# Gate b projected in two halves of its columns, one of them in front of the first latent; down weights of the plain pairs laid out by output tile

## The chip, the cores and the metric
The kernel runs on all 8 NeuronCores of one Trainium2 chip, in float32. The metric is the device time of the slowest core in microseconds, the median of several runs. The cores exchange nothing: each computes what it needs of the shared parts again and writes the 64 rows of the output that are its own.

## What is computed
One encoder block over T = 528 tokens (16 meta tokens and 512 real ones) of width 1024:

```python
h = h + 0.5 * swiglu(rmsnorm(h, ffn1_norm), ffn1_w_gate, ffn1_w_up, ffn1_w_down)   # d_ff = 2816
xn = rmsnorm(h, mix_norm)
c_q, c_kv, k_r, q_na, k_na, v_na, g_a, g_b = split(xn @ w_in)     # g_a, g_b: 1024 columns each
o_a = mla_mixer(c_q, c_kv, k_r, ...)       # latent attention, 8 heads, dense
o_b = na_mixer(q_na, k_na, v_na, ...)      # 2-D neighbourhood attention, 8 heads
merged = sigmoid(g_a) * (o_a @ w_branch_a) + sigmoid(g_b) * (o_b @ w_branch_b)
h = h + merged @ w_out
h = h + 0.5 * swiglu(rmsnorm(h, ffn2_norm), ffn2_w_gate, ffn2_w_up, ffn2_w_down)
return h[16:]
```

## The kernel before
Stages. The first feed-forward block and the keys and values are computed for all 528 tokens on every core, since every query looks at them; queries, gates, the merge and the second feed-forward block only for the core's own 64 tokens. In the shared part weights stand still in TensorE and tokens stream past in two halves of 264 columns; products there are made of three passes over parts split in a high and a low one (hi x hi, hi x lo, lo x hi), so each weight piece is first split by ScalarE (hi) and VectorE (lo). In the own part the 64 tokens are the stationary operand and weights stream past as they were loaded; the two halves of a weight row go to partitions 0 to 63 and 64 to 127 of one PSUM bank.

The first block goes through 22 tiles of 128 hidden columns in 11 pairs. Pairs 0 and 1 are the plain pairs (PLAIN = 2): jobs g0, u0, g1, u1, g2, u2, g3, u3, then eight down jobs d1.0 to d1.7, one for each output tile m of 128 columns, each summing over the four hidden tiles i = 0 to 3. Pairs 2 to 10 use Strassen-like products, 7 for the gate (a2.1 to a2.7) and 7 for up (b2.1 and so on), for which VectorE makes sums of the raw weights (w_sum, L1741 to L1746) that need both pieces of a pair, g6 and g7 for pair 3. FIRST_UNITS gives TensorE's order for pair 2, with the d1 jobs among it: `d0 d1 d2 d3 a1 a2 d4 a6 a7 a5 d5 d6 d7 a4 a3 b1 b2 b6 b7 b5 b4 b3`. VectorE's order around it is written out: behind add_down(1, 7) come the splits of d4 and d5, take_last(2, "a"), then sum_weights(3, "a"), the split of a3.p0, and take_first(2, "b"), the sum into hid at L1764 for which TensorE's b2.5 waits.

Behind the pairs the order on TensorE is q, hT, ga, ssx, rot, nk, rs, tq, lat0, uq, lat1, nks, lss, nv, uk0 to uk3, uv0, kr, tmq, uv1, uv2, NS, S0, B0, B1, S1, gb, T0, B2, S2, T1, NT, B3, S3, V0 and so on to V3, then bb, baa, ba, the output projection (outa to out), and the second feed-forward block in three chunks: G0, U0, G1, T.0, U1, D0, G2, T.1, U2, D1a, T.2, D1, D2. Here lat0 and lat1 are the two latent tiles of the keys and values (three passes, 48 matmuls each), gb is the projection of gate b by own_projection (8 pieces gb.0 to gb.7 of 128 x 1024, one for each contraction tile), S0 to S3 are scores of head pairs, B0 to B3 their norms spread over partitions, T the transposed probabilities, D the down projection of the second block.

PSUM is kept as four pairs of banks; the number behind a job's name in the list `late` is its pair, and a job waits until the job before it on that pair has been read out. gb uses pair 2, and B2 is the next on it; ScalarE frees it in gate_b_out, which stands behind near_exponents.

Loads. One queue, SyncE's, loads all 192 weight pieces of up to 512 KB in the order of piece_list. Each piece goes to a slot of SBUF. assign_slots takes the pieces in order and gives each the slot that comes free first: a slot is free once the job has passed that its last piece is used until (the third entry of a piece). load(c) then waits on the semaphore of jobs for that value and issues the transfer, and all later loads stand behind it. Job d1.7 is the last user of d0 to d3, so four loads are tied to it. By this rule before: d5 waits for a2.2, g6, g7, u6, u7, d6 and d7 for d1.7; out.0 to out.3 for the four steps of nv, out.4 to out.6 for the end of nv, out.7 for uk3, G0.0 for tmq, G0.1 and G0.4 for uv2, G0.5 for S0, G0.2 for S1, the next eight up to U0.2 for the eight steps of gb, U0.3 for S2.

Of the kernel before, what the change touches and what calls it, by code (L numbers as in the profile page):

```python
# [106 lines left out]
def job_list():  # L107

    jobs = [(n, None) for n in ("g0", "u0", "n1", "g1", "u1")]
    jobs += [(n, None) for n in ("g2", "u2", "g3", "u3")]  # L110
    for j in range(PLAIN, DUOS):
        jobs += [(f"d{j - 1}.{n[1]}" if n[0] == "d" else f"{n[0]}{j}.{n[1]}", None) for n in units(j)]
    jobs += [(f"d{DUOS - 1}.{m}", None) for m in range(DK)]
    late = ("q:0 hT:2 ga:3 ssx:1 rot:2 nk:1 rs:0 tq:3 lat0:0 uq:2 lat1:0 nks:2 lss:0 nv:3 uk0:1 uk1:2 uk2:0 uk3:3 "
# [3 lines left out]
    return jobs + [(n, int(p)) for n, p in (x.split(":") for x in late.split())]  # L118
# [12 lines left out]
def piece_list():  # L131

    pieces = []
    for n in FIRST_SPLITS:
        pieces += [(n, PIECE, f"d{PLAIN - 1}.7" if n[0] == "d" else n)]
    for j in range(PLAIN, DUOS):
        for n, x in (("g", "a"), ("u", "b")):
            pieces += [(f"{n}{2 * j + e}", PIECE, f"{x}{j}.{(2, 4)[e]}") for e in range(2)]
        pieces += [(f"d{i}", PIECE, f"d{j}.7") for i in (2 * j, 2 * j + 1)]
    pieces += [(f"q.{k}", QLORA + HEADS * HD, "q") for k in range(DK)]  # L140
    pieces += [(f"ga.{k}", PIECE, "ga") for k in range(DK)]
    pieces += [(n, PIECE if n != "rot" else DK * 2 * ROPE, n) for n in ("rot", "lat0", "lat1")]
    pieces += [(f"nk.{n}", PIECE, "nk") for n in range(PAIRS)]
    pieces += [(f"nv.{k}", PIECE, "nv") for k in range(DK // 2)]
    pieces += [(f"uq.{k}", HEADS * QK, "uq") for k in range(QL)]
    pieces += [("uk", PIECE, "uk3"), ("uv", PIECE, "uv2")]
    pieces += [(f"gb.{k}", PIECE, "gb") for k in range(DK)]
    pieces += [(f"bb.{k}", PIECE, "bb") for k in range(PAIRS)]
    pieces += [(f"ba.{k}", PIECE, "ba") for k in range(PAIRS)]
    pieces += [(f"out.{k}", PIECE, ("outa", "outb", "out", "out")[k // 2]) for k in range(DK)]  # L150
    for names in (("G0", "U0", "G1", "U1", "D0"), ("G2", "U2", "D1"), ("D2",)):
        for n in names:
            w = CHUNKS[int(n[1])]
            if n[0] == "D":
                pieces += [(f"{n}.{k}", PIECE, "D1a" if n == "D1" and k < w // P else n) for k in range(2 * w // P)]
            else:
                pieces += [(f"{n}.{k}", 2 * w, ("G0a", "G0b", "G0", "G0")[i // 2] if n == "G0" else n)
                           for i, k in enumerate(UP_ORDER)]
    return pieces
# [43 lines left out]
def build(nc, weights, xT, gains, mats, ropek, ropeq, qkgain, bias, mask, out):  # L203
    with ExitStack() as ctx:
# [529 lines left out]
        def _(pe):  # L734
# [55 lines left out]
            def plain_down(m, pairs):  # L790

                b = FIRST_DOWN_BANKS[m]
                for i in range(2 * pairs[0], 2 * pairs[-1] + 2):
                    for n, (hi, right) in enumerate(((True, 0), (True, 1), (False, 0))):
                        w = weight(f"d{i}", m)[0 if hi else 1]
                        for a in range(2):
                            block_ = 2 * (i % 2) + a
                            x = (hid_hi, hid_lo)[right][:, block_, :] if i < 2 else pair1((pair1_hi, pair1_lo)[right], block_)
                            mm = nc.tensor.matmul(banks(b)[:, a, :], w, x, start=i == 0 and n == 0, stop=i == 3 and n == 2)
                return mm  # L800

            def plain_downs_ahead():
                pe.wait_ge(hid_split, 2)
                split_done(pe, "d1")
                for m in range(AHEAD):
                    if m == 1:
                        pe.wait_ge(hid_ready, 3)
                    else:
                        pe.wait_ge(gate_scaled, 3 if m == 0 else 4)
                    plain_down(m, (0,))  # L810

            def down(j, m):

                begin(f"d{j}.{m}")
                if j == PLAIN - 1:
                    if m == 0:
                        pe.wait_ge(hid_split, 2 * PLAIN)
                        split_done(pe, "d3")
                    if FIRST_DOWN_AFTER[m]:
                        pe.wait_ge(h_added, FIRST_DOWN_AFTER[m])  # L820
                    end(plain_down(m, (1,) if m < AHEAD else (0, 1)), JOB_STEPS[f"d{j}.{m}"])
                    return
# [92 lines left out]
            def halves(name, p, k, n, lhs, cols=None, start=True, stop=True):  # L915
# [4 lines left out]
                                          start=start, stop=stop)  # L920
                return mm

            def own_projection(job_name, n, cols=None):
                p = begin(job_name)
                for k in range(DK):
                    if job_name == "q":
                        pe.wait_ge(ev("xg_even" if k % 2 == 0 else "xg_odd"), k // 2 + 1)
                    arrived(pe, f"{job_name}.{k}")
                    lhs = xg[:, k, 0:OWN] if job_name != "gb" else xg_own[:, k, :]
                    end(halves(f"{job_name}.{k}", p, k, n, lhs, cols, k == 0, k == DK - 1))  # L930


# [66 lines left out]
            def latent(name):  # L999
# [5 lines left out]
                                      (xg_hi[:, k, :], xg_lo[:, k, :]), k == 0, k == DK - 1)  # L1005
                end(mm)

            latent("lat0")


# [158 lines left out]
                                                  na_PT[0:rows, x, n, r], start=x == 0, stop=x == 1)  # L1169
                end(mm)  # L1170

            pe.wait_ge(ev("xg_own"), 1)

            keys_up(0)
            keys_up(1)
# [9 lines left out]
            spread_norms(0)  # L1185
            spread_norms(1)
            scores(1)
            own_projection("gb", SPLIT)
            turn_probs(0)
            spread_norms(2)  # L1190
            scores(2)
# [110 lines left out]
        def _(act):  # L1302
# [182 lines left out]
            def latent_squares(t):  # L1485
                released(act, f"lat{t}")
                nc.scalar.activation(lat_sq[:, t, :], lat[:, t, :], square).then_inc(ev("lat_squared"), 1)

            key_split_hi("nv.2")
            latent_squares(0)  # L1490

# [88 lines left out]
                                               accum_out=exp_sum[:, n:n + 1])  # L1580
                ins.then_inc(ev("na_exp_done"), 1)

            def gate_b_out():
                job(act, "gb")
                frees(nc.scalar.activation(gate_b[:], bank(JOB_PAIR["gb"]), copy, scale=own_rstd[:, 0:1]), "gb")

            def near_turned():
                job(act, "NT")
                p = JOB_PAIR["NT"]
# [22 lines left out]
            norms_spread(1)  # L1612
            exponents(0)
            near_exponents()
            gate_b_out()
            exponents(1)
            norms_spread(2)
            turned(0)
# [653 lines left out]
def weight_pieces(a):  # L2272
# [14 lines left out]
    for i in range(FC):  # L2287
        piece[f"g{i}"] = tile(gate[:, P * i:P * i + P])
        piece[f"u{i}"] = tile(up[:, P * i:P * i + P])
        piece[f"d{i}"] = rows(down, i)  # L2290
    w = a["w_in"][0]
    cq, ckv, kr, nq, nk, nv, ga, gb = np.split(w, np.cumsum([QLORA, KVLORA, ROPE, 512, 512, 512, D]), axis=1)
    for k in range(DK):
        piece[f"q.{k}"] = np.concatenate([rows(cq, k), rows(nq, k)], 1)
        piece[f"ga.{k}"], piece[f"gb.{k}"] = rows(ga, k), rows(gb, k)
    piece["rot"] = stacked(np.concatenate([kr, kr[:, SWAP]], 1))
    for t in range(KL):
        piece[f"lat{t}"] = tile(ckv[:, P * t:P * t + P])
# [63 lines left out]
```

## Time and profile before
| | us |
|---|---|
| median of 3 runs | 573.36 (572.95 to 574.03) |
| the profiled execution | 570.84 |
| its span on the slowest core, core 3 | 569.0 |
| spans of the eight cores | 565.3 to 569.0 |
| TensorE busy (span of core 3) | 549.7 (97%) |
| VectorE, ScalarE, GpSimd busy | 380.4, 212.4, 45.3 |
| transfers | 101.99 MB, mean 179 GB/s |

Times inside an execution are counted from the first instruction of the core. A busy share of TensorE of 97% is an average over stages: what a stage is worth is told by what ends its waits. In views by instruction, a row has start, busy time, engine, line, operation, what it writes and reads, its shape and the count merged in it; in brackets stands the idle time of that engine before it and what ended it. A float32 matmul is shown as two entries, as is its weight load. Columns of a table of windows are explained where it stands.

### The profile page before, as it was taken

The numbers are of one execution on the slowest core, as the hardware profiler recorded it, in microseconds if no ns is written. First come the engines' busy times: TensorE is split into PE (matmuls) and PEld (weight loads), VectorE is DVE, ScalarE is ACT, GpSimd is POOL, SyncE is SP. The second block draws the span as 40 slices with busy tenths as digits, with TensorE's granted clock in tenths as the row PEclk, the third lists the DMA queues.
The fourth block names the chain that finished last, engine by engine and source line by source line (L and its number), as shares of the span: only waits on it lengthen the run. The fifth ranks groups of instructions, "written<-read, shape, count | busy, mean of one in ns | idle before, by whom it ended". The sixth has DMA issues, their size and how long they took to land. (4 is left out here: it accounts for less than half of the span.)

```text
span 569.0 us, 9745 instructions; the slowest of 8 cores (565.3 to 569.0 us)
## 1 busy us (share of the span) xinstructions
PE 549.7 (97%) x4099; PEld 469.9 (83%) x4099; DVE 380.4 (67%) x488; ACT 212.4 (37%) x302; POOL 45.3 (8%) x25
## 2 busy tenths in 40 slices
PE   8999999799999999999999999999999999999976
PEld 7999999799999999999999999985987746533321
DVE  4899987797988889797988986572866473200000
ACT  5836523333424434133424432053723657030000
POOL 0024000000000000000000100050183200000000
PEclk8999999799999999999999999999999999999999
DMA  7953114622324241421324231499995879999996
GB/s 213 317 185 102 38 38 134 199 75 60 133 69 149 75 149 42 145 75 55 139 68 149 75 130 36 130 311 322 318 330 191 264 243 330 341 338 313 333 326 229
DMA packets 31211, 101.99 MB, mean 179 GB/s; under 512 B 3648, under 2 KB 5184, under 8 KB 31168
## 3 DMA queue, kind: packets, MB, share of 16 engines
q1 hardware_dynamic: 30480, 100.82, 54.6%
q8 instruction: 32, 0.52, 0.4%
q10 hardware_dynamic: 688, 0.56, 0.3%
q14 instruction: 11, 0.09, 0.1%
HBM read 100.56 MB, written 0.26 MB: 177 GB/s over the span
## 5 line engine op out<-in xcount | busy, mean ns | idle before, releaser
L646 PE MATMUL ps<-xo_hi,slot_lo 128*128 128x264 f32 x288 | 82.1, 285 | 0.0
L646 PE MATMUL ps<-xo_hi,w_op_b 128*128 128x264 f32 x252 | 72.8, 289 | 2.9 <-DVE hid L1764 2.9
L646 PE MATMUL ps<-xo_lo,w_op_b 128*128 128x264 f32 x252 | 73.0, 290 | 0.0
L1731 DVE SCALAR_TENSOR_TENSOR h<-ps,h 128x528 f32<-128x528 f32 x80 | 56.0, 701 | 23.7 <-PE ps L835 17.4
L646 PE MATMUL ps<-xo_lo,w_op_a 128*128 128x264 f32 x252 | 71.6, 284 | 0.0
L646 PE MATMUL ps<-xo_hi,w_op_a 128*128 128x264 f32 x252 | 71.3, 283 | 0.0
L646 PEld LDWEIGHTS ps<-xo_hi,slot_lo 128*128 128x128 f32 x288 | 54.8, 190 | 0.0
L835 PE MATMUL ps<-hid_lo,down_hi 128*128 128x264 f32 x256 | 51.9, 284 | 0.0
L835 PE MATMUL ps<-hid_hi,slot_lo 128*128 128x264 f32 x256 | 51.9, 284 | 0.0
L835 PE MATMUL ps<-hid_hi,down_hi 128*128 128x264 f32 x256 | 51.6, 283 | 0.0
L1338 ACT ACTIVATE hid_hi<-hid 128x528 fp32r<-128x528 f32 x20 | 12.9, 646 | 103.2 <-PE ps L835 75.3
L646 PEld LDWEIGHTS ps<-xo_hi,w_op_b 128*128 128x128 f32 x252 | 48.8, 193 | 3.1 <-DVE hid L1764 3.1
L646 PEld LDWEIGHTS ps<-xo_lo,w_op_b 128*128 128x128 f32 x252 | 48.6, 193 | 0.0
L646 PEld LDWEIGHTS ps<-xo_hi,w_op_a 128*128 128x128 f32 x252 | 47.5, 189 | 0.0
L646 PEld LDWEIGHTS ps<-xo_lo,w_op_a 128*128 128x128 f32 x252 | 47.3, 188 | 0.0
L835 PEld LDWEIGHTS ps<-hid_hi,down_hi 128*128 128x128 f32 x256 | 39.7, 188 | 0.0
L835 PEld LDWEIGHTS ps<-hid_hi,slot_lo 128*128 128x128 f32 x256 | 39.6, 188 | 0.0
L919 PE MATMUL ps<-slot,x_T 128*64 128x512 f32 (+1 forms) x192 | 39.1, 559 | 0.5 <-DVE x_T L2137 0.5
L835 PEld LDWEIGHTS ps<-hid_lo,down_hi 128*128 128x128 f32 x256 | 39.5, 188 | 0.0
L919 PEld LDWEIGHTS ps<-slot,x_T 128*64 128x64 f32 x192 | 13.4, 137 | 22.8 <-issue 22.0
L646 PE MATMUL ps<-xo_hi,w_sum_lo_b 128*128 128x264 f32 x108 | 31.2, 289 | 0.0
L646 PE MATMUL ps<-xo_hi,w_sum_lo_a 128*128 128x264 f32 x108 | 30.7, 284 | 0.0
(336 smaller groups left out, 1191.0 us busy)
## 6 DMA issues: line engine op xcount, KB each, us to landing
slot<-weights SPq DMA_DIRECT2D x162, 512.0 KB, 10.0
slot<-weights SPq DMA_DIRECT2D x19, 384.0 KB, 17.5
slot<-weights SPq DMA_DIRECT2D x8, 448.0 KB, 4.5
h<-xT SPq DMA_DIRECT2D x8, 264.0 KB, 8.0
slot<-weights SPq DMA_DIRECT2D x5, 256.0 KB, 8.2
m_k<-rot ACTq DMA_DIRECT2D x2, 264.0 KB, 11.1
na_bias<-bias SPq DMA_DIRECT2D x1, 416.0 KB, 9.4
out<-merged SPq DMA_DIRECT2D x1, 256.0 KB, 2.0
```

Of the source, the lines that this page charges most:

```text
L646: mm = nc.tensor.matmul(dst, x, y, start=first and n == 0, stop=last and n == 2)
L835: mm = nc.tensor.matmul(banks(b)[:, a, :], w, right[:, 2 * i + a, :], start=i == 0 and n == 0, stop=i == 1 and n == 2)
L919: mm = nc.tensor.matmul(bank(p)[OWN * e:OWN * (e + 1), 0:hi - lo], lhs, slot(name)[:, lo:hi], start=start, stop=stop)
L1338: nc.scalar.activation(to, hid[:, c, :], copy).then_inc(hid_hi_done, 1)
L1731: stt(two(h[:, m, :]), banks(b), 0.5, two(h[:, m, :]), mul, add).then_inc(h_added, 1)
```

## The change
Two edits.

1. Down weights of the plain pairs. Piece d_k, for k = 0 to 3, held the rows of hidden tile k for all eight output tiles. Now it holds, for output tiles 2k and 2k + 1, the blocks of all four hidden tiles. Job d1.m needs only piece d_(m // 2); that piece is used until d1.1, d1.3, d1.5 or d1.7, and TensorE waits for the split of each piece ahead of the first job that uses it. The pieces are loaded and split in the same order as before.
2. Gate b. The 1024 columns of gate b are cut into two halves, each made of half of the columns for either group of partitions. A piece gb0.r or gb1.r holds two contraction tiles of one half; there are four of each. Job gb0 stands between tq and lat0 on TensorE (and the wait for xg_own with it), gb1 where gb stood; both use pair 2, so uq waits for gb0 to be read and B2 for gb1. A half has 16 matmuls of 256 columns. ScalarE reads gb0 out behind the queries of the neighbourhood attention and ahead of the split of nv.2, and gb1 where it read gb. The eight pieces keep their places in the order of loads.

By the planner's rule the loads then wait as follows: d5 for d1.1, g6 for d1.3, g7 for a2.2, u6 for d1.5, u7, d6 and d7 for d1.7; bb.3 to ba.3 for steps of nk and gb0 and for lat0; out.0 to out.2 for steps of uq, out.3 for lat1, out.4 to out.7 for the four steps of nv, G0.0, G0.1 and G0.4 for the end of nv, G0.5 for uk3, G0.2 for tmq, G0.3 and G0.6 for uv2, G0.7 for S0, U0.0 for S1, U0.1, U0.4, U0.5 and U0.2 for the four steps of gb1, and from U0.3 on each load for the same job as before.

```diff
-    late = ("q:0 hT:2 ga:3 ssx:1 rot:2 nk:1 rs:0 tq:3 lat0:0 uq:2 lat1:0 nks:2 lss:0 nv:3 uk0:1 uk1:2 uk2:0 uk3:3 "
-            "uv0:1 kr:0 tmq:2 uv1:1 uv2:0 NS:2 S0:3 B0:1 B1:2 S1:0 gb:2 T0:0 B2:2 S2:3 T1:1 NT:2 B3:3 S3:0 V0:1 "
+    late = ("q:0 hT:2 ga:3 ssx:1 rot:2 nk:1 rs:0 tq:3 gb0:2 lat0:0 uq:2 lat1:0 nks:2 lss:0 nv:3 uk0:1 uk1:2 uk2:0 uk3:3 "
+            "uv0:1 kr:0 tmq:2 uv1:1 uv2:0 NS:2 S0:3 B0:1 B1:2 S1:0 gb1:2 T0:0 B2:2 S2:3 T1:1 NT:2 B3:3 S3:0 V0:1 "
...
-        pieces += [(n, PIECE, f"d{PLAIN - 1}.7" if n[0] == "d" else n)]
+        pieces += [(n, PIECE, f"d{PLAIN - 1}.{2 * int(n[1:]) + 1}" if n[0] == "d" else n)]
...
-    pieces += [(f"gb.{k}", PIECE, "gb") for k in range(DK)]
+    pieces += [(f"gb0.{k}", PIECE, "gb0") for k in range(DK // 2)]
+    pieces += [(f"gb1.{k}", PIECE, "gb1") for k in range(DK // 2)]
...
-                        w = weight(f"d{i}", m)[0 if hi else 1]
+                        w = weight(f"d{m // 2}", 2 * PLAIN * (m % 2) + i)[0 if hi else 1]
...
             def plain_downs_ahead():
                 pe.wait_ge(hid_split, 2)
-                split_done(pe, "d1")
                 for m in range(AHEAD):
+                    split_done(pe, f"d{m // 2}")
...
-                        split_done(pe, "d3")
+                    split_done(pe, f"d{m // 2}")
...
+            def half_projection(name):
+                p = begin(name)
+                for k in range(DK):
+                    if k % 2 == 0:
+                        arrived(pe, f"{name}.{k // 2}")
+                    for e in range(2):
+                        at_ = QUARTER * (2 * (k % 2) + e)
+                        mm = nc.tensor.matmul(bank(p)[OWN * e:OWN * (e + 1), 0:QUARTER], xg_own[:, k, :],
+                                              slot(f"{name}.{k // 2}")[:, at_:at_ + QUARTER], start=k == 0, stop=k == DK - 1)
+                    if k % 2:
+                        end(mm)
...
+            pe.wait_ge(ev("xg_own"), 1)
+            half_projection("gb0")
             latent("lat0")
...
-            pe.wait_ge(ev("xg_own"), 1)
...
-            own_projection("gb", SPLIT)
+            half_projection("gb1")
...
+            def gate_b_out(n):
+                job(act, f"gb{n}")
+                frees(nc.scalar.activation(gate_b[:, QUARTER * n:QUARTER * (n + 1)], bank(JOB_PAIR[f"gb{n}"])[:, 0:QUARTER],
+                                           copy, scale=own_rstd[:, 0:1]), f"gb{n}")
+
+            gate_b_out(0)
             key_split_hi("nv.2")
...
-            gate_b_out()
+            gate_b_out(1)
...
+    for k in range(2 * PLAIN):
+        piece[f"d{k}"] = np.concatenate([rows(down, i)[:, P * m:P * m + P] for m in (2 * k, 2 * k + 1)
+                                         for i in range(2 * PLAIN)], 1)
```

## Rows read from the trace of the kernel before
**Rows 1.** Spans of the cores, with the mean granted clock of TensorE.
```profile
core 1: 568.6 us, clock 0.997
...
core 3: 569.0 us, clock 0.991
```
**Rows 2.** End of core 3's chain of waits: start us, us, what.
```profile
546.49 18.25 DMA slot<-weights
...
564.78 1.10 PE ps L919 x4
```
**Rows 3.** TensorE's waits on core 3, 540 to 569 us: us, times, longest.
```profile
PE ps L919 <- DMA slot<-weights: 5.5, 13, 1.2
```
**Rows 4.** Windows, core 3: us, engines busy (instructions), TensorE clock, DMA share, GB/s.
```profile
373.00:427.00 54.00, 53.22 (x349) 40.75 (x348) 32.92 (x47) 25.30 (x45) 20.33 (x12) 1.00 1.00 324
...
432.00:462.00 30.00, 29.14 (x182) 21.41 (x180) 20.48 (x14) 13.50 (x22) 6.66 (x4) 1.00 0.66 209
480.00:564.00 84.00, 77.71 (x430) 29.06 (x429) 6.28 (x13) 11.45 (x20) 0.00 (x0) 1.00 1.00 330
```
**Rows 5.** TensorE's timeline near 100 us on cores 3, 4 and 1, two rows each.
```profile
102.70 0.59 PE L646 MATMUL ps<-xo_hi,w_op_b 128*128 128x264 f32 x1 [2.92 <-DVE hid L1764]
...
109.84 0.28 PE L646 MATMUL ps<-xo_hi,w_op_a 128*128 128x264 f32 x1
...
100.37 0.39 PE L646 MATMUL ps<-xo_hi,w_op_b 128*128 128x264 f32 x1 [0.70 <-DVE hid L1764]
...
105.71 0.28 PE L646 MATMUL ps<-xo_hi,w_op_a 128*128 128x264 f32 x1
...
104.16 0.59 PE L646 MATMUL ps<-xo_hi,w_op_b 128*128 128x264 f32 x1 [3.16 <-DVE hid L1764]
...
110.06 0.28 PE L646 MATMUL ps<-xo_hi,w_op_a 128*128 128x264 f32 x1
```
**Rows 6.** VectorE's timeline on core 3, the first weight sum of pair 3.
```profile
98.15 0.69 DVE L1741 TENSOR_TENSOR w_sum_a<-slot 128x512 f32<-128x512 f32 x1 [2.59 <-issue]
```
**Rows 7.** The loads at 91.1 and 91.5 us on core 3.
```profile
L689 SPq DMA_DIRECT2D slot<-weights x2: 328/378/429, 91.1 to 91.5; - x2
...
DMA to landing us min/median/max: 4.6/5.6/6.6
```
**Rows 8.** TensorE's timeline on core 3, start of d1.4 behind a2.2.
```profile
73.77 0.40 PE L799 MATMUL ps<-hid_hi,down_hi 128*128 128x264 f32 x2
```
**Rows 9.** A window right behind the wait of rows 5, core 3, columns as in rows 4.
```profile
104.00:106.00 2.00, 2.00 (x11) 2.00 (x11) 2.00 (x3) 0.00 (x0) 0.00 (x0) 0.50 1.03 338
```
**Rows 10.** TensorE's timeline on core 3, gb, and baa with ba.
```profile
462.06 7.09 PE L919 MATMUL ps<-slot,xg_own 128*64 128x512 f32 x32
...
484.49 3.67 PE L1132 MATMUL ps<-slot,o_T 128*64 128x256 f32 x32
```
**Rows 11.** TensorE's timeline on core 3, starts of lat0, uq, lat1 and nks.
```profile
411.90 0.51 PE L653 MATMUL ps<-xg_hi,lat_hi 128*128 128x264 f32 x2
...
419.50 2.16 PE L919 MATMUL ps<-slot,cq_T 128*64 128x384 f32 x12 [0.72 <-issue]
421.59 0.51 PE L653 MATMUL ps<-xg_hi,lat_hi 128*128 128x264 f32 x2
...
427.58 1.57 PE L1021 MATMUL ps<-na_ksq,mat 128*128 128x208 f32 x8
```
**Rows 12.** ScalarE's timeline on core 3, gate b read out.
```profile
469.19 0.69 ACT L1585 ACTIVATE gate_b<-ps,own_rstd 128x512 f32<-128x512 f32 x1 [2.86 <-PE ps L919]
```
**Rows 13.** Loads of gb.2 and gb.3 (the last issued), on core 3, then core 1.
```profile
L689 SPq DMA_DIRECT2D slot<-weights x2: 967/1008/1050, 395.2 to 396.3; - x2
DMA to landing us min/median/max: 17.7/18.0/18.2
...
L689 SPq DMA_DIRECT2D slot<-weights x2: 1497/2006/2515, 396.8 to 398.3; - x2
...
DMA to landing us min/median/max: 18.1/18.2/18.3
```

More of the change, by code:

```diff
@@ L928, in own_projection @@
                     arrived(pe, f"{job_name}.{k}")
-                    lhs = xg[:, k, 0:OWN] if job_name != "gb" else xg_own[:, k, :]
+                    lhs = xg[:, k, 0:OWN]
                     end(halves(f"{job_name}.{k}", p, k, n, lhs, cols, k == 0, k == DK - 1))
@@ L1581, in near_exponents @@
                 ins.then_inc(ev("na_exp_done"), 1)
-            def gate_b_out():
-                job(act, "gb")
-                frees(nc.scalar.activation(gate_b[:], bank(JOB_PAIR["gb"]), copy, scale=own_rstd[:, 0:1]), "gb")
             def near_turned():
@@ L2294, in weight_pieces @@
         piece[f"q.{k}"] = np.concatenate([rows(cq, k), rows(nq, k)], 1)
-        piece[f"ga.{k}"], piece[f"gb.{k}"] = rows(ga, k), rows(gb, k)
+        piece[f"ga.{k}"] = rows(ga, k)
+    for n in range(2):
+        part = [np.concatenate([rows(gb, k)[:, SPLIT * e + SPLIT // 2 * n:SPLIT * e + SPLIT // 2 * (n + 1)] for e in range(2)], 1)
+                for k in range(DK)]
+        for r in range(DK // 2):
+            piece[f"gb{n}.{r}"] = np.concatenate(part[2 * r:2 * r + 2], 1)
     piece["rot"] = stacked(np.concatenate([kr, kr[:, SWAP]], 1))
```

## The prediction
> **What bounds the kernel now.** First the spans of the cores: the slowest, core 3, takes 569.0 us, core 1 568.6 us [rows 1]. Next the end. In the chain of waits of core 3 the last load is issued at 546.49 us and lands 18.25 us later, at 564.74, and the last four matmuls start 0.04 us after that [rows 2]. In the last 29 us TensorE waits for weights 13 times, 5.5 us in all [rows 3]. The end is therefore set by the stream of weights. The reader should see in the table of windows that this stream runs full from 480 to 564 us (a DMA share of 1.00, 330 GB/s), that it was just as full from 373 to 427 (324 GB/s), and that from 432 to 462 it has holes: a share of 0.66 over 30 us, so 10.2 us of transfer are unused, while TensorE is busy for 29.14 of the 30 [rows 4]. SyncE waits there for slots that are not free yet. So before some 366 us (the last product of the pairs, which frees the slots of ga) TensorE's work is the bound, and whatever it gains moves the start of the full stream too; from 432 us on it is the slots.
>
> **The plain pairs' down weights.** The largest wait of TensorE in the long first part is 2.92 us at 102.70, ended by VectorE's sum into hid [rows 5]. Ahead of that sum VectorE sat idle for 2.59 us, until 98.15, in front of the weight sums of pair 3 [rows 6]. They need g6 and g7, whose loads are the first two behind the job d1.7: issued at 91.1 and 91.5, landed 4.6 and 6.6 us later, the second at 98.1 [rows 7]. VectorE starts when g7 lands. With the layout by output tile d0 is done with at job d1.1, d1 at d1.3, d2 at d1.5. By the planner's rule d5 then takes the slot of d0, g6 that of d1, and g7 the one that d5 had, free after a2.2. That job ends at 73.8, and d1.3, two products of 12 matmuls before it, at 70.9 [rows 8]: g6 comes 20 us sooner, g7 17, u6 (behind d1.5) follows, and the idle 2.59 us go. d0 to d3 hold other columns than before and are loaded at the same times and split in the same order, so the ready times of the first downs don't change.
>
> What that is worth is more than the wait. From the start of its gap (102.70 - 2.92 = 99.78) core 3 needs until 109.84 to reach the first product of pair 3, 10.1 us; core 4, which is not held up as long, has a gap of 0.70 and gets from 99.67 to 105.71, 6.0 us [rows 5]. Of the 4.0 us between them 2.2 are waiting. The rest is core 3's granted clock, 0.50 (1.2 of 2.4 GHz) right behind the idle stretch [rows 9]. Core 1 has a gap of 3.16 and needs from 101.00 to 110.06, so it gives 3.0 us [rows 5]. Bounds of this step: nothing on a core like core 4, 4.0 on core 3. What is late next is core 4's 0.70 us. No other wait stands between there and 366 us, so TensorE carries all of it to the start of the stream.
>
> **Gate b in halves: TensorE.** Before, gb is 16 matmuls of 512 columns in 7.09 us, and baa with ba is 16 of 256 columns in 3.67 us [rows 10]. Two halves are 2 x 3.6 = 7.2 us: 0.1 more. A half of 3.6 us now lies ahead of lat0. There it covers two waits: lat0 takes from 411.90 to 419.50 less a gap of 0.72, 6.9 us, for the 48 matmuls that lat1 does from 421.59 to 427.58 in 6.0 (VectorE and GpSimd split its inputs while it runs), and then that gap of 0.72 in front of uq [rows 11]. 1.6 us go, since those engines wait for nk alone and keep their times. The wait for xg_own, moved ahead of gb0, costs nothing: GpSimd writes it behind the last down jobs, while q runs. From uq to S1 TensorE is 3.6 - 1.6 = 2.0 us later than before, the other engines with it; behind the shorter gb1 it is 3.5 us less than that, 1.5 sooner. A part is given back. gb also covered the first softmax. ScalarE frees gb's pair behind the near exponents, which end at 469.19 - 2.86 = 466.33 [rows 12] and 2.0 us later now, at 468.3; gb1 ends at 467.6 and T0 at 468.4, and the copy of half a gate takes some 0.4 us. B2, which needs that pair, starts some 0.35 us behind T0 (before, 0.1), and about 1.15 us remain. As the end hangs on the stream, they are not added at the end.
>
> A rule speaks against the split: the Trainium skill, TensorE: Matmul & The Clock Gate, section LDWEIGHTS (loading the stationary operand), puts a weight load at its columns over 1.2, in ns, some 53 for 64 columns; 16 more loads, none hidden, would be an estimated 0.9 us, which would leave 0.3 of the 1.15. The measured 3.67 us for 16 matmuls of half width decides against it.
>
> **Gate b in halves: the queue.** gb0 needs its four pieces before lat0, and they still stand behind uv in the stream. On core 3 the fourth, issued at 396.3, lands 18.2 us later at 414.5; gb0, from 411.9 with 0.9 us for each piece, wants it at 414.6: no wait. On core 1, issued at 398.3, it lands 18.1 us later at 416.4, wanted at 414.8: 1.6 us of waiting [rows 13]. So this costs 0 to 1.6, and behind it are queued lat0 and all that follows on TensorE.
> But more slots are free early. By the planner's rule the loads up to out.6 could be issued at the end of nv before, and up to G0.4 now, four pieces more; at S1 up to G0.2 before and U0.0 now, again four; at the end of gb or gb1 it is U0.2 in both, and from S2 on each load waits for the same job. A piece of 512 KB takes 1.6 us at 324 to 330 GB/s. Four of them brought into the holes are 6.4 us, less the 2.0 us by which the jobs that free the slots there come later: the stream is 4.4 us ahead at S1. It keeps that if it stays full. The gb jobs released eight loads in 7 us, now four in 3.5, and S2 follows 1.15 us sooner than before; with 4.4 us less of a queue pieces still land some 6 us behind their issue. At the end the last load lands 4.4 us earlier (core 1: 4.4 - 1.6 = 2.8). TensorE doesn't become the bound: of the last 14 groups each takes 1.1 us alone [rows 2] but 0.9 in a row (7.09 / 8 [rows 10]), so without waits they would end 5.5 + 13 x 0.2 = 8.1 us sooner, and 9 with the 1.15.
> Bounds: 0, if the stream gives the lead back, and 9, where TensorE takes over. I take 4.4, which is counted in pieces.
>
> **Sum.** Core 3: 569.0 - 4.0 - 4.4 = 560.6. Core 1: 568.6 - 3.0 - 2.8 = 562.8. The slowest is now another one, at about 562.5, 6.5 us below 569.0. The profiled execution took 570.84 us and would take 564.3; the median of the three runs, 573.36, lies 2.5 us above it, and with the same difference gives 566.9.
>
> **Rivals.**
> 1. The lead of the stream is given back: the cores are nearer together and each gets less when all are full at once, or the queue runs dry around S2. Against it: 324 and 330 GB/s in two full stretches. Then only the 3.5 us from the early stage remain: 569.9.
> 2. The early wait stays in another form, VectorE being late with something else. Against it: core 4. Then 573.4 - 4.4 = 569.0.
> 3. More than forecast: gb0 finds its weights on every core and the lead is five pieces (6.0 us): 573.4 - 4.0 - 6.0 = 563.4.
> 4. Slower: gb0 starves, in front of lat0. If its fourth piece makes TensorE idle as long as the gap at 102.70 did, some 3 us, the clock falls as it did there [rows 9] and lat0 runs at half rate for some 4 us: 3 + 4 = 7 us, and the slots come free that much later, so the lead turns into a loss of 7 - 4.4 = 2.6. With an early stage that brings nothing, as on core 4, it is 576.0. It decides from an idle stretch like that one; core 1's lateness is 1.6.
> 5. The edit doesn't do what it says: slots free early, but no load that matters comes sooner: 573.4.
>
> **Chances and range.** Forecast (565 to 568.5) 0.60, rival 1 0.14, rival 2 0.09, rival 3 0.10, rival 4 0.04, rival 5 0.03. With 4, 5 and the outer parts of 1 and 3 left out the range is 563.2 to 570.3. About 0.2% is what a measurement of this kernel can tell from no change. Faster 0.93, same 0.03, slower 0.04.
>
> **What would show it.** Right: g6 and g7 issued near 71 and 74 us; no wait over 1 us near 100 us on any core and a clock of 1.00 there; spans of the cores closer together; no gap in front of uq; a DMA share over 0.75 from 432 to 462; the last load landing some 8 us earlier on core 3. Wrong: over 2 us of waiting at gb0, a share well below 0.95 between 465 and 480, or the last 14 groups without waits.

## The result, and the profile after
The changed kernel takes 567.5 us (median of four runs, 566.64 to 569.06), the kernel before 573.15 beside it. The ratio is 0.990, 95% interval 0.9884 to 0.9916: 5.7 us faster. In some executions of the experiments below, some cores have a lower mean granted clock than in the others, mostly 0.95 or less, and take 2 to 11% longer, with the kernel before as well; they are left out, and where only some cores of an execution count, the text names them.

| us | before | after |
|---|---|---|
| median of the runs | 573.15 | 567.5 |
| profiled execution | 570.84 | 566.64 |
| its slowest span | 569.0 (core 3) | 564.8 (core 4) |
| mean of its eight spans | 567.2 | 562.8 |
| longest wait of TensorE near 100 us | 3.16 (core 1) | 0.59 (core 5) |

Spans of the cores of the changed kernel (to compare with [rows 1]):
```profile
core 1: 560.7 us, clock 1.000
...
core 3: 564.2 us, clock 1.000
core 4: 564.8 us, clock 0.997
```
TensorE's timeline on core 3, then core 4, then core 1, near 100 us (as [rows 5]):
```profile
102.83 0.39 PE L648 MATMUL ps<-xo_hi,w_op_b 128*128 128x264 f32 x1 [0.25 <-DVE hid L1782]
...
101.58 0.39 PE L648 MATMUL ps<-xo_hi,w_op_b 128*128 128x264 f32 x1 [0.25 <-DVE hid L1782]
...
102.94 0.39 PE L648 MATMUL ps<-xo_hi,w_op_b 128*128 128x264 f32 x1 [0.57 <-DVE hid L1800]
```
The 2.92 and 3.16 us are gone, and core 4's 0.70 has become 0.25. A wait of 0.57 to 0.59 behind it is new on the cores where the long one used to swallow it (core 4 had it before, too). The loads that had caused the long wait, g6 and g7, are among the three issued from 69 to 77 us on core 3. They stand here with the window that showed a clock of 0.50 before ([rows 7], [rows 9]; the columns are those of [rows 4]):
```profile
L691 SPq DMA_DIRECT2D slot<-weights x3: 327/328/328, 69.4 to 76.7; - x3
...
DMA to landing us min/median/max: 3.3/3.3/3.7
```
```profile
104.00:106.00 2.00, 2.00 (x17) 1.80 (x15) 2.00 (x3) 0.00 (x0) 0.00 (x0) 1.00 0.03 10
```
g7 lands at 80.0 us instead of 98.1. In the middle, TensorE's timeline on core 4: gb0 with its waits, lat0 and uq (as [rows 11]), then gb1, T0 and B2:
```profile
408.88 1.08 PE L933 MATMUL ps<-slot,xg_own 128*64 128x256 f32 x8
410.24 1.08 PE L933 MATMUL ps<-slot,xg_own 128*64 128x256 f32 x8 [0.27 <-DMA slot<-weights]
411.53 1.08 PE L933 MATMUL ps<-slot,xg_own 128*64 128x256 f32 x8 [0.21 <-DMA slot<-weights]
413.75 1.08 PE L933 MATMUL ps<-slot,xg_own 128*64 128x256 f32 x8 [1.14 <-DMA slot<-weights]
414.76 0.51 PE L655 MATMUL ps<-xg_hi,lat_hi 128*128 128x264 f32 x2
...
420.81 2.16 PE L921 MATMUL ps<-slot,cq_T 128*64 128x384 f32 x12
...
462.21 3.67 PE L933 MATMUL ps<-slot,xg_own 128*64 128x256 f32 x32
465.92 0.63 PE L1128 MATMUL ps<-mat,prob 128*128 128x128 f32 x4
...
466.90 0.39 PE L1094 MATMUL ps<-packed_hi,spread 32*128 32x264 f32 x1 [0.24 <-ACT gate_b L1507]
```
The gap of 0.72 in front of uq is gone and lat0 takes 6.05 us (414.76 to 420.81). Core 4 pays 1.62 us of waiting inside gb0, the fourth piece alone 1.14. B2 waits 0.24 us for the read-out of gb1.

The window of 432 to 462 us on core 3 (as [rows 4]: share and GB/s in the last two columns), then TensorE's waits for weights at the end of core 3, as [rows 3], and the end of core 4's chain, as [rows 2]:
```profile
432.00:462.00 30.00, 29.99 (x188) 22.12 (x188) 20.72 (x14) 14.55 (x25) 7.58 (x4) 1.00 0.83 279
```
```profile
PE ps L921 <- DMA slot<-weights: 3.2, 9, 1.0
```
```profile
542.86 17.64 DMA slot<-weights
560.54 1.10 PE ps L921 x4
```
The share of this stretch rises from 0.66 to 0.83 on core 3, and the end is what it was: a load that lands 18 us behind its issue, and four matmuls. The waits at the end have shrunk from 5.5 to 3.2 us on the same core.

**A boundary for comparing runs.** To split a span into a front and a rear part one needs a place that every kernel has. TensorE waits 0.41 us for hid_lo in front of the last eight down jobs of pair 10, and nowhere else near there. From the first instruction of the core to that row is the "front", from that row to the start of the last four matmuls is the "rear". Each core's times count from its own first instruction, so a small difference between the fronts says that the cores needed the same time, not that they were at the same place at the same moment. On core 3 before and after:
```profile
369.13 0.39 PE L847 MATMUL ps<-hid_hi,down_hi 128*128 128x264 f32 x1 [0.41 <-DVE hid_lo L1721]
```
```profile
367.43 0.39 PE L849 MATMUL ps<-hid_hi,down_hi 128*128 128x264 f32 x1 [0.41 <-DVE hid_lo L1739]
```
This row lies 3.0 us behind the end of the job b10.3 on core 3 in both; from b10.3 to the end of the last product, which some of the expectations speak of, is about 4.0 us more than the rear. Means over the eight cores of one profiled execution, worked out from these rows and the last rows of the eight timelines:

| kernel | front | rear | front, lowest and highest |
|---|---|---|---|
| before | 367.3 | 195.6 | 364.8, 369.8 |
| after | 365.6 | 193.0 | 363.8, 367.4 |
| edit 1 alone (e8) | 364.5 | 195.8 | 362.8, 365.8 |
| edit 2 alone (e9) | 366.9 | 190.3 | 363.9, 370.1 |
| both, gb0 loaded sooner (e6) | 364.9 | 191.8 | 363.2, 367.4 |
| the same once more (e10) | 364.3 | 191.9 | 363.6, 366.0 |
| both halves early (e7) | 364.8 | 199.0 | 364.0, 365.9 |

The holes of the stream have to be looked for from this boundary, too. The window of 432 to 462 us counts from the start of the core, and in a kernel whose front is shorter it meets later work: with edit 1 alone its share is already 0.80 on core 3. Counted from 64 to 94 us behind the boundary, core 3 has 0.69 before, 0.72 with edit 1 alone and 0.84 in the changed kernel:
```profile
433.13:463.13 30.00, 29.13 (x183) 21.07 (x183) 20.45 (x16) 14.61 (x23) 5.53 (x3) 1.00 0.69 216
...
426.83:456.83 30.00, 29.99 (x187) 21.24 (x187) 21.43 (x17) 15.36 (x24) 5.48 (x3) 1.00 0.72 229
...
431.43:461.43 30.00, 30.00 (x186) 22.43 (x187) 20.15 (x14) 14.57 (x24) 8.15 (x4) 1.00 0.84 282
```
The means over the cores of these windows are 0.72 before, 0.73 in e8, 0.83 in e9, 0.85 in e10 and 0.86 in the changed kernel. So it is edit 2 that fills the holes.

### The profile page after: what moved, and what is told of

It reads as the page before. It is cut to its first block, busy times and chain, and to the rows that moved or that the text cites. A ratio compares the mean times of both kernels' runs of the same rounds, so it can differ in the third digit from the quotient of the medians.

```text
span 564.8 us, 9816 instructions; the slowest of 8 cores (560.7 to 564.8 us)
## 1 busy us (share of the span) xinstructions
PE 546.9 (97%) x4131; PEld 469.1 (83%) x4131; DVE 378.8 (67%) x488; ACT 212.2 (38%) x303; POOL 45.3 (8%) x25
## 4 chain that ended last, share of the span: by engine, by line
PE 72%; DMA 11%; DVE 8%; SPq 3%; ACT 2%; issue 2%; POOL 1%; DVEq 0%
PE ps L648 31%; PE ps L837 16%; DMA slot<-weights 11%; PE ps L921 9%; PE ps L801 3%; PE ps L655 3%; PE ps L662 2%; PE ps L1149 2%; PE ps L849 2%; POOL silu L2180 1%; DVE slot_lo L598 1%; DVE xo L1821 1%; SPq L691 1%; SPq L694 1%; DVE rstd L1721 1%
## 5 line engine op out<-in xcount | busy, mean ns | idle before, releaser
L648 PE MATMUL ps<-xo_hi,w_op_b 128*128 128x264 f32 x252 | 71.6, 284 | 0.8 <-DVE hid L1800 0.6
L648 PE MATMUL ps<-xo_lo,w_op_b 128*128 128x264 f32 x252 | 71.8, 285 | 0.0
L648 PEld LDWEIGHTS ps<-xo_hi,w_op_b 128*128 128x128 f32 x252 | 47.5, 188 | 1.2 <-DVE hid L1800 0.8
L648 PEld LDWEIGHTS ps<-xo_lo,w_op_b 128*128 128x128 f32 x252 | 47.4, 188 | 0.0
L655 PE MATMUL ps<-x_hi,first_hi 128*128 128x264 f32 x128 | 27.1, 294 | 3.7 <-DVE x_lo L1710 1.9
```

Of the source, the lines that this page charges most:

```text
L648: mm = nc.tensor.matmul(dst, x, y, start=first and n == 0, stop=last and n == 2)
L655: mm = nc.tensor.matmul(dst[:, a, :], x, y[:, a * HALF:(a + 1) * HALF], start=first and n == 0, stop=last and n == 2)
```

## The experiments
A column "slowest" has the mean of the slowest core's span over the runs in which all eight cores count, a column "mean" the mean of all cores of these runs.

### Each edit alone
e1_downs and e8_downs_again are the layout of the down weights with gate b as before:
```diff
-    late = ("... tq:3 gb0:2 lat0:0 uq:2 ... S1:0 gb1:2 T0:0 ...
+    late = ("... tq:3 lat0:0 uq:2 ... S1:0 gb:2 T0:0 ...
```


> The down weights' layout alone; gate b is projected as before. Theory (the wait for g7 and the halved clock behind it are what the slow cores lose): no wait over 1 us near 100 us on any core, a clock of 1.00 there, and the time 3 to 4 us below the kernel before, about 569.6. Rival A (something else holds VectorE up): the wait stays, 573. On the lead of the stream, which shrank from 4.65 us at U0.0 to 2.55 at the last load between the two kernels' traces: if it was lost because the cores are nearer in step, it shows here too, as a stretch from the landing of U0.0 to that of D2.5 of 93 us in place of 91.0; if it belongs to the gate's move, the stretch is 91 us here.

> The layout of the plain pairs' down weights alone, once more, to have its time beside the kernel before. Theory: the early stage is a gain of its own on the cores that waited there, 5.7 us from b2.7 to b2.3 on all of them, and nothing behind b10.3 changes: that job to the end takes 199 to 200.5 us as before. The slowest core is then some 2 us earlier than before, ratio 0.995 to 0.998. Rival (the two edits need each other): within 0.2% of the kernel before.

e2_gate and e9_gate_again are the halves of gate b with the down weights as before:
```diff
-        pieces += [(n, PIECE, f"d{PLAIN - 1}.{2 * int(n[1:]) + 1}" if n[0] == "d" else n)]
+        pieces += [(n, PIECE, f"d{PLAIN - 1}.7" if n[0] == "d" else n)]
```


> The gate in halves alone, with gb0 in front of lat0; down weights as before. Theory (four more pieces are brought into the holes from 432 to 462 us): DMA share of that stretch over 0.8 in place of 0.66, the wait near 100 us as before, and from the last product of the pairs to the end of D2 about 197 us in place of 199.7, so some 570.4. With the whole lead of 4.4 us kept it would be 568.8 and 195.3. Rival (the lead comes to nothing without the other edit): 573.

> Gate b in halves alone, with the down weights as before. Theory: from b10.3 to the last product 196 to 198 us as in the changed kernel, and a wait of up to 3 us with a clock near 0.50 behind it near 103 us on some cores. Ratio 0.992 to 0.996; with the other edit alone it adds up to the 0.99 of both. Rival (the gain of the gate is only that of the early stage): within 0.2%.

Measured. The times of e1 and e2 (581.18 and 584.36 us, with 585.21 before) settle nothing, as most cores of their executions are among those left out. In e1 cores 6 and 7 have a rear of 195.6 and 195.3. In e2 cores 4 to 7 have 189.5 to 191.6, mean 190.3. The second try has the times. Edit 1 alone: 568.84 us against 570.73, ratio 0.9963 (0.9949 to 0.9978). Edit 2 alone: 567.24, ratio 0.9937 (0.9922 to 0.9953), rear 190.3 once more.

| spans, us | slowest | mean |
|---|---|---|
| before, that batch | 569.1 | 566.1 |
| edit 1 alone (e8) | 566.8 | 565.0 |
| edit 2 alone (e9) | 565.1 | 561.7 |
| before, the batch of changed_again | 569.9 | 567.1 |
| changed_again | 564.3 | 561.4 |

Edit 1 without edit 2, TensorE on core 3: no long wait; and edit 2 without edit 1, TensorE on core 0 and the window behind:
```profile
98.23 0.39 PE L646 MATMUL ps<-xo_hi,w_op_b 128*128 128x264 f32 x1 [0.23 <-DVE hid L1764]
```
```profile
103.29 0.39 PE L648 MATMUL ps<-xo_hi,w_op_b 128*128 128x264 f32 x1 [3.17 <-DVE hid L1782]
...
104.00:106.00 2.00, 2.00 (x11) 2.00 (x10) 2.00 (x3) 0.00 (x0) 0.00 (x0) 0.50 1.06 326
```
What follows. The wait and the clock of 0.50 near 103 us belong to the old layout of the down weights, and nothing else brings them back or takes them away. On the slowest core edit 1 is worth 2.2 us, edit 2 4.0. The gains of the two, 0.37% and 0.63%, add up to the 1.00% of both: the edits don't need each other. Where e9 missed its expectation is the rear, 194.3 us from b10.3 where 196 to 198 stood: alone, the halves give 5.4 us there, 2.7 more than beside edit 1.

e1's expectation held a test of that. From the landing of U0.0 to that of D2.5, the last load, it takes 91.0 us before and 93.1 in the changed kernel; with edit 1 alone 93 would speak for cores that are nearer in step, 91 for the move of the gate. It is 90.95 with edit 1 alone (e8; 91.1 on cores 6 and 7 of e1), but also 90.9 with edit 2 alone (e9; 90.9 in e2). Neither edit alone costs the stream anything. Only kernels with both do: 93.1, 92.7 (changed_again, cores 0 to 5), 92.6 (e6) and 92.5 (e10), and 92.4 on the two cores of e3 below.

### The halves without the move
e3_halves_at_gb has both edits and the two halves one behind the other where gb stood:
```diff
-    late = ("... tq:3 gb0:2 lat0:0 uq:2 ... S1:0 gb1:2 T0:0 ...
+    late = ("... tq:3 lat0:0 uq:2 ... S1:0 gb0:2 gb1:3 T0:0 ...
```


> Both edits, but both halves of gate b stand where gb stood, between S1 and T0, gb0 on pair 2 and gb1 on pair 3. Theory (the place is what counts, a half costs nothing): the time of the down weights' edit alone plus 0.1 us, about 569.7; the gap in front of uq is back; DMA share from 432 to 462 us near 0.66. Rival (it is the halving, by freeing slots or by cheaper matmuls, that gains): the changed kernel's 567.5.

Measured on cores 4 and 5: spans 567.1 and 565.1, rear 198.1 and 196.8 (before: 194.9 to 196.3). T0 begins 102.7 and 102.5 us behind b10.3, where it was 101.7 to 102.9 before, and the 32 matmuls of half width take 7.13 us where 16 of full width took 7.09 [rows 10]. The gap in front of uq is back. The share of 432 to 462 is 0.76 on core 5, not near 0.66, but that window counts from the start; behind the boundary the two cores have 0.71, as before. Core 5:
```profile
456.52 7.13 PE L933 MATMUL ps<-slot,xg_own 128*64 128x256 f32 x64
...
PE ps L921 <- issue: 0.7, 1, 0.7
...
432.00:462.00 30.00, 29.52 (x212) 21.27 (x212) 20.13 (x19) 16.95 (x33) 3.44 (x2) 1.00 0.76 242
```
So cutting gate b brings nothing; the place of the first half does. Why the rear of these two cores is 1 to 2 us longer than the mean before is open.

### Does the stream still set the end?
e4_half_tail_loads leaves out half of the width of the loads of D1 and D2, the last pieces of all; the products read old data there.
```diff
             def load(c):
                 name, width, _ = PIECES[c]
+                if name[0:2] in ("D1", "D2"):
+                    width //= 2
```


> The changed kernel, but the 14 last pieces (D1 and D2) are loaded by half their width; the other half of each slot keeps what stood there, so the down projection of the last two chunks is not what the reference has. That takes some 11 us of transfer from the stream and nothing from TensorE. Theory (the stream sets the end): all waits in the last 14 groups go and the end moves to where TensorE alone puts it, 14 x 0.88 + 0.5 behind U2, 6 to 7 us below the changed kernel, about 561. Rival (TensorE is the bound at the end): within 1 us of 567.5.

Measured: no wait for weights at the end. Twelve cores of its runs count; their spans are 552.0 to 556.4 us, 554.3 in the mean, where such cores of changed_again have 561.7. On core 4 of the profile, whose clock was low only ahead of the boundary, the rear is 185.0. The end of its chain holds TensorE alone:
```profile
560.77 8.76 PE ps L923 x40
569.55 0.69 DVE merged L2173
```
So the stream is still the bound, by 193.0 - 185.0 = 8 us, and TensorE doesn't take over before that.

### Is a short queue of loads a slow one?
e5_four_outstanding lets each load from U1.0 on wait until the load four places ahead has landed. It takes nothing away and frees no slot later.
```diff
                 if before:
                     sp.wait_ge(jobs, before)
+                if c >= 146:
+                    arrived(sp, PIECES[c - 4][0])
```


> The changed kernel, with each load from U1.0 on issued only when the piece four before it has landed, so that at most four transfers are under way; before, some twelve are. Question: does a short queue slow the stream? In the changed kernel the stretch from G0.3 to U1.0, whose loads are issued only 4 to 8 us ahead of their landing, ran at 307 GB/s, against 328 in the kernel before, and this is where most of the lost lead went. Theory (a short queue leaves DMA engines idle now and then): the stretch from U1.0 to D1.0 falls from 313 to 300 GB/s or less and the end comes 2 to 4 us later than the changed kernel's. Rival (the rate is set by HBM or by what the other cores do, not by the depth of the queue): 310 to 325 GB/s and the same end within 1 us.

Measured in two runs: 568.67 us, ratio 0.995 (0.9931 to 0.9968), against 0.9906 for the changed kernel in the same batch: 2.5 us lost, as the theory had it. The rate fell less than it had said, to 309 GB/s from U1.0 to D1.0 where 300 or less stood. Loads on core 3 from issue to landing between 500 and 530 us, and the window of 480 to 552, in the changed kernel and with four outstanding:
```profile
L691 SPq DMA_DIRECT2D slot<-weights x23: 443/1178/3601, 497.7 to 529.6; - x23
...
DMA to landing us min/median/max: 15.3/17.7/21.2
...
480.00:552.00 72.00, 68.77 (x395) 26.86 (x391) 6.28 (x13) 8.38 (x16) 0.00 (x0) 1.00 1.01 325
```
```profile
L693 SPq DMA_DIRECT2D slot<-weights x21: 327/328/328, 500.4 to 528.7; - x21
...
DMA to landing us min/median/max: 4.3/5.5/6.5
...
480.00:552.00 72.00, 67.23 (x355) 24.42 (x351) 4.74 (x10) 8.05 (x14) 0.00 (x0) 1.00 0.99 318
```
Over the eight cores the window has 314 to 320 GB/s with four outstanding (mean 316.4) and 325 to 328 without (mean 327.0). A queue of 5.5 us costs 3% of the rate while the DMA engines' share still reads 0.99. That is with the short queue kept up for the whole stretch; the changed kernel's queue is that short only in the stage of the holes (three loads around 437 us and three around 459 us land 4.0 to 6.5 us behind their issue on core 3). Nor does the short queue alone explain what the changed kernel loses: e9 has the same one at U0.0 (5.6 us from issue to landing in both, 8.3 before) and loses nothing.

### The order of gb0's loads
e6_gb0_sooner and e10_gb0_sooner_again put uk and uv behind gb0's four pieces:
```diff
-    pieces += [("uk", PIECE, "uk3"), ("uv", PIECE, "uv2")]
     pieces += [(f"gb0.{k}", PIECE, "gb0") for k in range(DK // 2)]
+    pieces += [("uk", PIECE, "uk3"), ("uv", PIECE, "uv2")]
```


> The changed kernel with the four pieces of gb0 loaded ahead of uk and uv. Theory (on some cores gb0 starves: 1.14 us and 0.3 us of waiting on core 4 of the changed kernel's trace, and the slots behind it come free as much later): no wait at gb0 on any core, TensorE up to 1.5 us sooner there on the cores that had it, the slowest cores' end 0.5 to 1.5 us sooner, so 566 to 567. Rival (it is hidden by the stream at the end): the changed kernel's time within 0.3 us.

> Both edits, and the four pieces of gb0 loaded ahead of uk and uv, once more. Theory: no wait for weights in front of lat0 on any core, the products between lat0 and S1 0.5 us sooner than in the changed kernel, and with them the slots that hold the stream there: 195.5 to 196.5 us from b10.3 to the last product, ratio 0.987 to 0.990. Rival (the order of these loads is worth nothing): as the changed kernel, 0.990 and 197 us.

Measured: 565.0 us, ratio 0.9883 (0.9868 to 0.9898), and 564.27, ratio 0.9881 (0.9864 to 0.9898); the changed kernel beside the first has 0.9906 (0.9889 to 0.9922). gb0 runs without a wait on every core; on core 0 of the second:
```profile
406.52 3.67 PE L933 MATMUL ps<-slot,xg_own 128*64 128x256 f32 x32
410.12 0.51 PE L655 MATMUL ps<-xg_hi,lat_hi 128*128 128x264 f32 x2
```
Counted from b10.3, uq starts 2.0 us later than before on all eight cores, as it was costed, instead of 2.5 in the mean in the changed kernel. uk and uv have time: their jobs come over 20 us behind lat0. This version beats the kernel before by 1.2%. Against the changed kernel the intervals touch, and only e6 has it in its own batch, so the 0.2% are not shown by the times alone; the waits of gb0 are gone on all 16 cores of the two profiles, and the rear is some 1 us shorter.

### Both halves early
e7_both_halves_early moves gb1 in front of lat1 too, with T0 behind S2:
```diff
-    late = ("... gb0:2 lat0:0 uq:2 lat1:0 ... S1:0 gb1:2 T0:0 B2:2 S2:3 T1:1 ...
+    late = ("... gb0:2 lat0:0 uq:2 gb1:3 lat1:0 ... S1:0 B2:2 S2:3 T0:0 T1:1 ...
```


> The changed kernel with gb1 moved too, to pair 3 between uq and lat1, and B2 and S2 put ahead of T0 to cover the first softmax. Theory (the end hangs on how many pieces are brought into the holes from 432 to 462 us): four more pieces, 6.4 us of transfer, less 3.6 us by which TensorE's jobs come later, so up to 2.8 us of lead more, of which the holes left (a share of 0.81 to 0.86 over 30 us, some 5 us) allow most; a new wait of some 1 to 2 us at T0 or T1 on TensorE, without effect on the end. 565 to 566. Rival (TensorE or the softmax chain becomes the bound, or the holes are full already): 567.5 or more, with few waits left in the last 14 groups.

Measured: ratio 1.0001 (0.9986 to 1.0016), the whole gain lost. The share of 432 to 462 rises to 0.94 (0.95 in the mean behind the boundary), so the slots do come free sooner. But gb1 had stood where TensorE would else wait for the first softmax. Core 0:
```profile
467.34 0.99 PE L1129 MATMUL ps<-mat,prob 128*128 128x128 f32 x4 [1.67 <-DVE prob L2086]
469.93 1.09 PE L1129 MATMUL ps<-mat,prob 128*128 128x128 f32 x4 [1.39 <-DVE prob L2086]
```
```profile
432.00:462.00 30.00, 30.00 (x181) 22.59 (x181) 19.00 (x13) 15.03 (x24) 8.21 (x4) 1.00 0.94 305
...
468.00:474.00 6.00, 4.62 (x20) 3.44 (x18) 3.70 (x8) 3.22 (x9) 0.00 (x0) 0.50 0.22 82
474.00:480.00 6.00, 6.00 (x56) 4.26 (x55) 2.07 (x4) 2.62 (x6) 0.00 (x0) 0.50 0.72 231
...
466.00:470.00 4.00, 1.27 (x6) 0.84 (x7) 3.15 (x8) 3.75 (x15) 0.00 (x0) 0.68 0.75 254
480.00:486.00 6.00, 6.00 (x66) 4.40 (x67) 0.00 (x0) 2.94 (x8) 0.00 (x0) 0.62 0.39 117
```
Two waits of 3.1 us together go with a granted clock of 0.50 (1.2 GHz) from 467.4 to 484.6 us (with 0.50 and 1.00 as the two levels, 0.68 over 4 us is 2.6 us at the lower, 0.62 over 6 us is 4.6); V3 ends 8 us later than in the changed kernel, the slots that the stream waits for come late with it, and its share falls to 0.22. That is the mechanism of the prediction's rival 4, at another place: an idle stretch, half the clock behind it, and the lead turned into a loss. It shows what the half that stayed at gb's place is worth. The expectation of 565 to 566 us had put these waits down as without effect; its rival, with 567.5 or more, came true.

### The changed kernel once more
changed_again is the changed kernel without an edit, beside e5 to e7.

> The changed kernel itself, on the same chip and in the same call as the others, so that they have a run of it beside them. Theory: 567.5; the stretch from U0.0 to D2.5 again near 321 GB/s, if the lost lead belongs to the kernel; near 328, as in the kernel before, if it belonged to that execution.

Measured: ratio 0.9906 (0.9889 to 0.9922), the same as the first time. Cores 0 to 5 of its profile have a rear of 190.8 to 195.5, mean 192.7, and need 92.7 us from U0.0 to D2.5, so the lost lead belongs to the kernel and not to one execution.

## Why the prediction was right, and where it was off
Forecast 566.9 us, measured 567.5, inside the range; but two of its terms were off and one difference hid them. Taken in its order:

- **What bounds the kernel: right.** e4 shows the stream as the bound before the end, with 8 us behind it until TensorE takes over; the prediction had 8.1, and 9 with the 1.15.
- **The plain pairs' down weights: mechanism right, size off.** On core 3 g6 and g7 are issued 17 and 15 us sooner and both land 18 us sooner, the wait and the clock of 0.50 go, and from the end of b2.7 to the first product of pair 3 it is 5.6 us on every core. At that place the gain is even a little larger than forecast: 10.1 - 5.6 = 4.5 us on core 3 and 3.5 on core 1, 2.2 in the mean of the eight cores. What failed is the term "core 3 - 4.0, core 1 - 3.0" carried to the end: edit 1 alone gives 2.2 us on the slowest core (1.9 us of the median). The prediction took the spans of one execution less this gain, as if nothing else set the cores apart. Something else does, which it left out: at the very start cores wait for x_lo for different times. On core 3 after, the front carries 4.1 us of such waits, and b2.7, from which the 4 us were to be won, ends at 102.6 us instead of 99.8:
```profile
PE ps L655 <- DVE x_lo L1710: 4.1, 2, 3.2
```
  In each of the four runs of the changed kernel one core of every pair (0 and 1, 2 and 3, and so on) has a span 1.5 to 6.3 us above the other's, and it isn't always the same one. What decides it is open.
- **Core 4's 0.70 as what is late next: wrong, harmless.** It became 0.25; the 0.57 behind it stayed.
- **Gate b in halves, TensorE: right.** gb0 and gb1 show 3.67 us each, but a row counts its last matmul to the end; from gb0's start to lat0's it is 3.60 (e10), twice that is 7.2, and the two in a row take 7.13 (e3), where gb took 7.09. So it is 0.1 or less, as forecast. By the Trainium skill, TensorE: Matmul & The Clock Gate, section LDWEIGHTS, it would have been an estimated 0.9; the rows decide for the smaller one. The gap of 0.72 and the slow start of lat0 went. uq is 2.0 us later where gb0 doesn't wait (e9, e10). S2 is 1.3 us sooner in the changed kernel, where 1.15 stood, and 1.8 in e9 and e10; T0 to B2 has a wait of 0.24 for the read-out.
- **gb0's wait for its pieces: right in size.** It was bounded at 0 to 1.6 us; it is 1.6 on core 4, of which the fourth piece is 1.14, 0.3 or less on cores 0, 3 and 7, nothing on the others. e6 and e10 take it away, and the rear is some 1 us shorter.
- **The lead of the stream: right at S1, partly given back later.** Counted from b10.3, U0.0 lands 4.65 us sooner than before in the mean of the eight cores (102.8 for 107.5), where 4.4 was forecast. But the last load, D2.5, lands only 2.55 sooner (195.9 for 198.45), and the rear is 2.6 us shorter where 4.4 stood. The step that failed is "it keeps that if it stays full". It stayed full, by share, but its rate fell: 480 to 552 us has 327 GB/s in the mean of the eight cores after and 332 before. Rival 1 named that. With edit 2 alone nothing of this happens: 332 GB/s, and the last load 5.3 us sooner. With edit 1 alone it is 331, with gb0 sooner 330 (e10). On core 3, edit 2 alone and then e10:
```profile
480.00:552.00 72.00, 69.20 (x375) 26.24 (x371) 5.59 (x12) 8.05 (x14) 0.00 (x0) 1.00 1.00 334
```
```profile
480.00:552.00 72.00, 67.90 (x363) 25.11 (x359) 4.85 (x11) 8.05 (x14) 0.00 (x0) 1.00 1.01 329
```
  One could argue that with the new layout the cores are nearer together (front from 363.6 to 366.0 in e10, from 363.9 to 370.1 in e9), so that all eight draw at their fullest at the same moment. The runs don't bear that out: e8 is as close together as e10, from 362.8 to 365.8, and gives nothing back, as its stretch from U0.0 to D2.5 is 90.95 us and its rear that of the kernel before. The loss of 1.5 to 2.1 us in that stretch comes only where both edits meet. A short queue alone is not it either (e9). No run sets the cores apart on purpose, and the cause stays open.

  Edit 1 leaves a second question. In its one profile (e8) the mean span is 564.6 us, 2.6 below the profile before, but over the runs of its batch it takes only 1.1 us off the mean. The first compares executions of two batches, and in that of e8 the runs of the kernel before have a mean of 566.1 us, 1 us less than the profile before. How much of its 2.2 us per core edit 1 keeps at the end is known no better than that.
- **The sum: right by two errors of opposite sign.** The slowest span was forecast at 562.5 and is 564.8, from the two terms above (for core 1, the slowest, the sum itself gives 562.8). Core 4, the slowest after, ends 4.2 us below core 3 before: 2.9 in the front, 1.3 in the rear. Against that, the median was put 2.5 us above the profiled execution, as before, and is 0.9 above it. The distance of one execution from the median is chance, and the prediction carried it over as if it belonged to the kernel.
- **Rivals.** 1 came true in part, as a rate. 2, 3 and 5 did not. 4 did not; e7 shows its mechanism elsewhere.
- **What would show it.** Two of the signs named didn't come. The spans of the cores are no closer together (560.7 to 564.8, 565.3 to 569.0 before), for the reason given at the down weights. The last load of core 3 lands at 559.9 instead of 564.7, 4.8 us earlier and not 8: its front is only 1.7 us shorter, and the stream gave back a part.

## What to carry to other kernels
When loads wait for slots, the gain of moving work is counted in the pieces that its earlier releases bring into holes of the stream; check that the work left behind still covers what it used to cover, since TensorE can lose more by an idle stretch than the stretch is long. Look for such holes at a distance from a job that every kernel has, not at a time from the start. Where several cores run the same program, a gain on the cores that were late isn't fully a gain of the whole: look who is slowest once it is gone. A lead at one point of a stream isn't yet a lead at its end; here two edits that each kept theirs lost some 2 us together. And put the loads of a job that moves forward ahead of those whose jobs come later; here that order took the waits of the moved job away and some 1 us off the rear.

## What the runs showed of the hardware
- Two waits of 1.67 and 1.39 us, ending 2.6 us apart, go with 17 us at a granted clock of 0.50 on core 0 of e7, the last 14 of them with TensorE busy without a gap. One wait of 3.17 us goes with 3.4 us at 0.50 on core 0 of e9 (by the rows below, 0.72 over 103 to 105 and 0.71 over 105 to 109, which is 1.1 and 2.3 us at the lower level). The length of the slow stretch doesn't follow from the length of the waiting: core 3 of e7 waits 3.0 us in all, as core 7 does, and has 0.83 over 464 to 484 where core 7 has 0.57, that is 6.8 and 17 us at the lower level. Nor does a wait of this size always bring one: core 3 of e2, left out above for its clock behind 400 us, has one of 2.96 us near 103 us, and its clock stays at 1.00 from 100 to 108.
```profile
103.00:105.00 2.00, 1.71 (x10) 1.71 (x11) 2.00 (x4) 0.00 (x0) 0.00 (x0) 0.72 1.14 350
105.00:109.00 4.00, 4.00 (x26) 4.00 (x26) 3.25 (x4) 0.65 (x1) 0.00 (x0) 0.71 0.61 239
...
464.00:484.00 20.00, 16.78 (x172) 11.33 (x174) 9.32 (x20) 14.35 (x36) 0.00 (x0) 0.83 0.61 201
464.00:484.00 20.00, 17.22 (x140) 12.80 (x142) 7.05 (x15) 10.77 (x33) 0.00 (x0) 0.57 0.48 163
```
- A DMA share of 0.96 to 1.01 goes with rates from 306 to 387 GB/s on a core. The share says that the engines have something to do, not how fast they do it. The highest rate is that of the core with the longest span, core 3 before, in the last full 2.5 us of its stream. By their own counts cores 0, 4 and 7 had their last load at 560.1 to 561.5 us, and its neighbour core 2 at 562.2:
```profile
555.00:560.00 5.00, 3.77 (x16) 0.62 (x12) 0.00 (x0) 0.00 (x0) 0.00 (x0) 1.00 1.00 306
561.00:563.50 2.50, 2.06 (x8) 0.29 (x8) 0.00 (x0) 0.00 (x0) 0.00 (x0) 1.00 0.96 387
```
  That fits cores taking rate from each other, but it is one core in one execution, and as each core's times count from its own start, the rows don't show that the others had really ended. The Trainium skill, HBM Reference, section Specifications (TRN2), says that the two cores of a pair share the bandwidth of their memory; no run here tells a pair's share from one of the whole chip.
